# Down projection of a streaming-encoder block: activation parts side by side, one 512-column matmul with w_hi

## The diff under test

The high and low parts of the activation lie side by side for each k, 256 tokens each. For each weight tile, `w_hi` is multiplied with both at once, 512 columns into a whole PSUM bank, and `w_lo` with the high part alone, 256 columns into the second half of the bank. A group now takes four banks, one for each output tile; the groups alternate between banks 4 to 7 and 0 to 3. Both halves of each bank are added to the residual, in two rounds of two additions. Waits for free banks follow the new order. (A new semaphore `x_part` is declared for the first round.)

```diff
--- before.py
+++ after.py
@@ -200,7 +200,8 @@
         fdw = at("fdw", [2 * H, 8, T], offset=64 * K1)
         idle_in = at("idle_in", [P, COLS], BF16, offset=72 * K1)
         mixHi, mixLo = at("mixHi", [P, KD, T], F32R, 0), at("mixLo", [P, KD, T], F32R, 16 * K1)
-        actHi, actLo = at("actHi", [P, FT, T], F32R, 0), at("actLo", [P, FT, T], F32R, 4 * FT * T)
+        act_parts = at("act_parts", [P, FT, 2, T], F32R, 0)
+        actHi, actLo = act_parts[:, :, 0, :], act_parts[:, :, 1, :]
         top[0] = 8 * FT * T
         gate_in = at("gate_in", [P, 2, 2, T + 4])
         gate_out = at("gate_out", [P, 2, T])
@@ -320,7 +321,7 @@
 
             return [(kk, m, first and kk == 0, last and kk == 1) for kk in range(2) for m in range(MT)]
 
-        down_banks = (SET_B, SET_D, SET_C, SET_A)
+        DOWN_BANKS = ((4, 5, 6, 7), (0, 1, 2, 3))
 
         def multiply_group(pe, n, g, c, only=(0, 1), between=None):
             opHi, opLo = {"h": (hHi, hLo), "mix": (mixHi, mixLo), "p": (pHi, pLo)}[g.operand]
@@ -865,13 +866,21 @@
                 n0 = n_down + g * KDN
 
                 def chunk(j, q, first=False, last=False):
-                    at_ = (lambda t, k: t[:, 2 * j + k, :]) if isinstance(q, int) else \
-                        (lambda t, k: t[:, bass.ds(q * (2 * RING) + (2 * j + k), 1), :])
-                    return multiply(pe, n0 + j, lambda k: at_(actHi, k), lambda k: at_(actLo, k),
-                                    pair_tiles(first, last), down_banks[g], q)
+                    n = n0 + j
+                    pe.wait_ge(w_lo_made, n + RING * q + 1)
+                    for i, (k, m, start, stop) in enumerate(pair_tiles(first, last)):
+                        both = act_parts[:, 2 * j + k, :, :] if isinstance(q, int) else \
+                            act_parts[:, bass.ds(q * (2 * RING) + (2 * j + k), 1), :, :].rearrange("p a b t -> p (a b) t")
+                        bank = DOWN_BANKS[g % 2][m]
+                        hi, lo = (w[:, n % RING, i * P:(i + 1) * P] for w in (w_hi, w_lo))
+                        pe.matmul(ps[:, bank, :], hi, both, start=start, stop=False, skip_group_check=True)
+                        mm = pe.matmul(ps[:, bank, T:2 * T], lo, both[:, 0, :], start=False, stop=stop, skip_group_check=True)
+                    return mm.then_inc(w_used, 1)
 
 
                 pe.wait_ge(ffn_lo, 2 * (NG - 1) if g == 0 else 2 * NG)
+                if g >= 2:
+                    pe.wait_ge(*evacuated[f"dn{g - 2}"])
                 for j in range(2):
                     chunk(j, 0, first=j == 0)
                 with pe.Fori(0, KDN // RING - 1) as q:
@@ -900,14 +909,14 @@
                 i = n // GROUP
                 if g.name[:2] == "pg" and c == 0:
                     if i < 2:
-                        pe.wait_ge(*evacuated[f"dn{i}"])
+                        pe.wait_ge(*evacuated["dn2"])
                         if i == 1:
                             pe.wait_ge(root_made, 3)
                     else:
                         pe.wait_ge(ple_sig, TT * (i - 1))
                 if g.name[:2] == "pp":
                     if i == 0:
-                        pe.wait_ge(*evacuated["dn2"])
+                        pe.wait_ge(*evacuated["dn3"])
                     else:
                         pe.wait_ge(ple_mul, TT * i)
                 if g.name == "pg0":
@@ -1178,6 +1187,18 @@
                     k = MT * i + 2 * b
                     dve.tensor_tensor(xT[:, k:k + 2, :], ps[:, banks[b], :].rearrange("p (a t) -> p a t", a=2),
                                       xT[:, k:k + 2, :], ALU.add).then_inc(x_new, 1)
+
+            def add_down(g):
+
+                banks = DOWN_BANKS[g % 2]
+                for half in range(2):
+                    for b in range(2):
+                        k = MT * g + 2 * b
+                        part = ps[:, banks[2 * b]:banks[2 * b] + 2, half * T:(half + 1) * T]
+                        if half:
+                            dve.wait_ge(x_part, 2 * g + b + 1)
+                        dve.tensor_tensor(xT[:, k:k + 2, :], part, xT[:, k:k + 2, :],
+                                          ALU.add).then_inc(x_new if half else x_part, 1)
 
             def stats(norm):
                 dve.wait_ge(root_made, norm + 1)
@@ -1556,7 +1577,7 @@
                         ffn_steps(c, 2 * (NG - 1), 0, n_down)
                     elif c == LEAD:
                         dve.wait_ge(w_used, n0)
-                        add_to_residual(2, g - 1, down_banks[g - 1])
+                        add_down(g - 1)
                         for k in range(MT * (g - 1), MT * g):
                             make_h(2, k, par_ple)
                 with dve.Fori(0, (KDN - peeled) // RING) as q:
@@ -1587,7 +1608,7 @@
                 make_lo(dve, n_ple + n)
                 if n == LEAD:
                     dve.wait_ge(w_used, n_ple)
-                    add_to_residual(2, NDN - 1, down_banks[NDN - 1])
+                    add_down(NDN - 1)
                     for k in range(MT * (NDN - 1), KD):
                         make_h(2, k, par_ple)
                 if n == STATS2_AT + LEAD - 1:
```

More of the change, by code:

```diff
@@ L245, in build @@
             sem, ("par_turned", "par_copied", "p_turned", "p_hi_made", "p_lo_made"))
-        x_turned, x_new = sem("x_turned"), sem("x_new")
+        x_turned, x_new, x_part = sem("x_turned"), sem("x_new"), sem("x_part")
         h_hi_made, h_lo_made = sem("h_hi_made"), sem("h_lo_made")
```

## What the kernel has to compute

```python
h = rmsnorm(x, ffn_norm_w[i])
g, up = jnp.split(h @ w_gate_up[i], [D_FF], axis=-1)      # D_FF = 5632
g = causal_dwconv(g, ffn_conv_w[i], ffn_conv_b[i])
x = x + (jax.nn.silu(g) * up) @ w_down[i]

h = rmsnorm(x, ple_norm_w[i])
gate = jax.nn.sigmoid(h @ w_ple_gate[i])
x = x + gate * (p[i] @ w_ple_proj[i])
return rmsnorm(x, final_norm_w)
```

## The kernel as it stood

| | |
|---|---|
| time, median of 3 runs | 1289.56 us (1288.95 to 1289.57) |
| span of the profiled execution | 1287.8 us |
| TensorE matmul busy | 1270.0 us (99%) |
| TensorE weight load busy | 1223.6 us (95%) |
| VectorE busy | 843.5 us (65%) |
| ScalarE busy | 601.8 us (47%) |
| HBM traffic | 176 GB/s over the span |
| TensorE's share of the chain that ended last | 96% |

### Its profile

How to read it: one execution, slowest core, us unless ns; L and a number is a source line. 1 busy time by engine, 2 the same in 40 slices (tenths; PEclk the granted TensorE clock), 3 DMA queues, 4 the chain that set the end, 5 groups by cost and what they waited for, 6 DMA issues and landing times.

```text
span 1287.8 us, 25067 instructions
## 1 busy us (share of the span) xinstructions
PE 1270.0 (99%) x9952; PEld 1223.6 (95%) x9952; DVE 843.5 (65%) x1068; ACT 601.8 (47%) x771; POOL 81.9 (6%) x80
## 2 busy tenths in 40 slices
PE   8999999999999999999999999999999999999997
PEld 6999998789999999999999999999999999999885
DVE  7898778678677666756665665676665464646554
ACT  4444555556444443444443444443444343434555
POOL 7100000001212100000000000000001010101000
PEclk9999999999999999999999999999999999999999
DMA  7465555434656566666666666666555656566662
GB/s 234 146 194 168 168 147 148 128 100 132 198 174 201 182 181 184 188 182 179 181 182 184 186 180 180 180 182 186 184 185 176 196 164 211 167 208 198 200 191 98
DMA packets 122052, 227.05 MB, mean 176 GB/s; under 512 B 11488, under 2 KB 12548, under 8 KB 121860
## 3 DMA queue, kind: packets, MB, share of 16 engines
q1 hardware_dynamic: 121988, 226.15, 57.9%
HBM read 224.03 MB, written 2.10 MB: 176 GB/s over the span
## 4 chain that ended last, share of the span: by engine, by line
PE 96%; DVE 2%; DMA 0%; ACT 0%; issue 0%; SPq 0%; ACTq 0%; DVEq 0%
PE ps L314 27%; PE ps L315 27%; PE ps L316 27%; PE ps L341 4%; PE ps L343 4%; PE ps L342 4%; DVE hLo L1172 1%; PE ps L727 1%; DVE w_lo L299 1%; PE ps L730 1%; PE ps L771 1%; PE ps L754 0%; PE ps L784 0%; PE ps L741 0%; DMA w_raw<-in_w_in 0%; PE ps L769 0%
## 5 line engine op out<-in xcount | busy, mean ns | idle before, releaser
L299 DVE TENSOR_TENSOR w_lo<-w_raw,w_hi 128x1024 fp32r<-128x1024 f32 x413 | 508.1, 1235 | 366.5 <-ACT w_hi L294 363.7
L294 ACT ACTIVATE w_hi<-w_raw 128x1024 fp32r<-128x1024 f32 x413 | 436.4, 1058 | 538.9 <-PE ps L316 495.1
L314 PE MATMUL ps<-hHi,w_hi 128*128 128x256 f32 x1984 | 565.4, 285 | 6.1 <-DVE hLo L1172 6.1
L315 PE MATMUL ps<-hLo,w_hi 128*128 128x256 f32 x1984 | 562.0, 283 | 0.0
L316 PE MATMUL ps<-hHi,w_lo 128*128 128x256 f32 x1984 | 562.0, 283 | 0.0
L314 PEld LDWEIGHTS ps<-hHi,w_hi 128*128 128x128 f32 x1984 | 380.9, 192 | 7.7 <-DVE hLo L1172 7.6
L315 PEld LDWEIGHTS ps<-hLo,w_hi 128*128 128x128 f32 x1984 | 381.0, 192 | 0.0
L316 PEld LDWEIGHTS ps<-hHi,w_lo 128*128 128x128 f32 x1984 | 380.9, 192 | 0.0
L314 PE MATMUL ps<-actHi,w_hi 128*128 (+1 forms) x704 | 196.9, 280 | 0.0
L316 PE MATMUL ps<-actHi,w_lo 128*128 (+1 forms) x704 | 196.9, 280 | 0.0
L315 PE MATMUL ps<-actLo,w_hi 128*128 (+1 forms) x704 | 196.9, 280 | 0.0
(11 more groups left out here) (233 smaller groups left out, 1000.7 us busy)
## 6 DMA issues: line engine op xcount, KB each, us to landing
w_raw<-in_w_gate_up SPq DMA_DIRECT2D x176, 512.0 KB, 4.0
w_raw<-in_w_in SPq DMA_DIRECT2D x88, 512.0 KB, 3.7
w_raw<-in_w_down SPq DMA_DIRECT2D x88, 512.0 KB, 4.6
w_raw<-in_w_out SPq DMA_DIRECT2D x32, 512.0 KB, 4.9
w_raw<-in_w_ple_gate SPq DMA_DIRECT2D x32, 512.0 KB, 4.7
w_raw<-in_w_ple_proj SPq DMA_DIRECT2D x4, 512.0 KB, 5.7
out_x<-out_tok SPq DMA_DIRECT2D x8, 256.0 KB, 3.1
xtok<-in_x SPq DMA_DIRECT2D x3, 512.0 KB, 8.2
```

Source lines behind the costliest of these rows:

```text
L294: act.activation(parts(n)[0], w_raw[:, n % RING, :], ACT.Copy).then_inc(w_hi_made, 1)
L299: dve.tensor_tensor(lo, w_raw[:, n % RING, :], hi, ALU.subtract).then_inc(w_lo_made, 1)
L314: pe.matmul(dst, hi, opHi(k), start=start and m % 2 == 0, stop=False, skip_group_check=True)
L315: pe.matmul(dst, hi, opLo(k), start=False, stop=False, skip_group_check=True)
```

## Measured

New time over old: 0.998, so close to no change.

The changed kernel took 1286.71 us (median of 13 runs, 1286.20 to 1286.92), the kernel before 1289.21 us beside it (13 runs, 1288.90 to 1289.57). The ratio is 0.998 with a 95% interval of 0.9972 to 0.9988, so it is 2.5 us faster.

The account below looks back on a forecast made before the run. The prediction took TensorE to bound the down projection: 6.3 ns saved on each of 704 pairs, 4.4 us in all, with the added additions off the path. It forecast 1285.0 us, 8 times in 10 within 1281.8 to 1288.0.

Parts of the forecast that it names:

- TensorE bounds the stage, and the saving is on the path.: Down projection: TensorE and its weight loads busy 60.00 of 60 us; all 4.4 us saved lies on the path setting the end.
- The size of the pair's saving: Down projection, per weight tile and k: 350.7 ns becomes 227.5 + 116.9 = 344.4 ns, saving 6.3 ns x 704 = 4.4 us.
- The reason for it, that a wide matmul costs less than two narrow ones.: Down projection: one 512-column matmul at 227.5 ns, read in the last stage, replaces two 256-column ones at 116.9 ns each.
- What is added is off the path: Four group boundaries: two more additions lengthen each by about 1.4 us on VectorE; about 2 us of slack remain.
- The strongest way to end slower: Additions delay splits or hLo tiles, TensorE stands about 1.5 us per boundary, width saves nothing: 1295 us; slower by over 0.2%: 0.06.

## Review

### Why the prediction was right in direction and too large

The main cause of the result: a 512-column matmul with `w_hi` alternating with a 256-column one with `w_lo` takes 346.7 ns where three of 256 columns took 352.0. Over 704 pairs that is 3.7 us. With narrow matmuls put back in the new layout the stage lasted 247.7 us as before and the kernel took 1290.0 us; with the standstills removed by moving a weight split the kernel took 1285.4 us, 3.75 us under the kernel before. In the changed kernel standstills of TensorE gave back 1.1 us, and about 2.5 us were left (1289.21 to 1286.71 us).

- **TensorE bounds the stage, and the saving is on the path.** Right. TensorE was busy 60.00 of 60 us before and after at a granted clock of 1.00.
- **The size of the pair's saving: 6.3 ns, 4.4 us.** Mis-sized: 5.3 ns, 3.7 us. The wide matmul's 227.5 ns was read in the last stage, where weights are the moving operand; in the down projection it took 229.2. The 116.9 ns of the narrow one came from dividing 60 us by the instructions that a window counts (60 over 513.5 is 116.8), and a window also counts those that only overlap its edges. By the stage's first and last start it was 117.3, and the distance of 0.94 us over eight, which the prediction also had, gives 117.5. The two errors partly cancelled.
- **The reason for it, that a wide matmul costs less than two narrow ones.** True only in this order. With the same matmuls in the order wide, wide, narrow, narrow a pair took 351.7 ns and the kernel 1289.6 us in one run; in a stream of wide ones alone one took 234.3 ns, as much as two narrow ones (234.7). The prediction carried a cost from one stream to another, and that the changed kernel happens to alternate the widths was luck: in the other order the same reasoning would have given 4.4 us where 0.2 were there.
- **"What is added is off the path", with 2 us of slack at the last boundary.** This is the step that failed. The two further additions took 1.20 us (2.48 instead of 1.28), and TensorE stood for 0.78 us at the last boundary and 0.3 us inside the stage. The slack at the last boundary was 0.6 us before the change, less than the two further additions take. The prediction counted TensorE's four chunks from where VectorE began to add (1177.8 us), though TensorE had gone on to the last stage at 1175.3. Its 2 us also come out only if the split takes about 1.2 us, while the first split behind the hLo tiles took 1.77. In the kernel before:

```profile
L299 DVE TENSOR_TENSOR w_lo<-w_raw,w_hi x4: 1210/1213/1768, 1183.8 to 1187.8; 128x1024 fp32r<-128x1024 f32 x4
```

```profile
1175.29 0.39 PE L341 MATMUL ps<-w_hi,hHi 128*128 128x512 f32 x1
...
1186.17 0.39 PE L341 MATMUL ps<-w_hi,hHi 128*128 128x512 f32 x1
```

The split was done at 1183.84 + 1.77 = 1185.6 us and TensorE began the fifth chunk at 1186.2. Between the split's end and TensorE's start lie another 0.15 us (1181.65 + 1.76 = 1183.41 to 1183.56 us in the changed kernel), so that 1.20 - 0.6 + 0.15 makes the standstill. With only one round of additions (the second halves of the banks left out of the residual) the kernel took 1285.35 us; with all four additions but the split moved ahead of two hLo tiles, 1285.44 us.

- **The strongest way to end slower: 1.5 us of standstill at each of four boundaries and no gain from width, 1295 us.** Its mechanism did act, at 0.78 us once, 0.15 us twice and nothing at one boundary, while the wide matmul did save. With narrow matmuls in the new layout, so without the saving, it showed as 1290.0 us.

The Trainium skill, "TensorE: Matmul & The Clock Gate", section "Back-to-back issue gap", gives columns / 2.4 GHz plus about 2.5 ns as the gap of an isolated matmul, and about 131 ns for 512 columns in a sustained stream. By the isolated gap, an estimate, the pair would save 2.5 ns, 1.8 us. The trace agrees with neither: 512 columns took 226.7 to 234.3 ns here, and over columns / 2.4 GHz a narrow one here carries 10.7 ns, a wide one in a stream of wide ones 21.0, and the pair in the changed kernel 26.7.

### What to carry to other kernels

Before taking a matmul's cost from another stage, measure it in the order in which it will run: here merging two matmuls into one wide one saved 5.3 ns when it alternated with a narrow one and 0.3 ns when the same work was ordered differently. Work added to an engine that is 55% busy isn't free if it stands in front of the next thing that the bounding engine waits for; count the slack from where the bounding engine begins the work that it still has in hand, with the duration of the very instruction, and put the urgent producer first. Take the cost of an instruction in a stream from its first and last start, not from a window's count.

### What the hardware showed that was not expected

- A matmul's overhead over its columns isn't a constant. From start to start, 256 columns took 117.3 ns in the down projection and 120.0 ns in the feed-forward's first projection (`w_gate_up`) at the same granted clock of 1.00; 512 columns took 226.7 ns each in the first four chunks of the last stage of the kernel before, where weights are the moving operand and all matmuls are wide, and 234.3 in the down projection with only wide ones. Why alternation of widths saves 5 ns wasn't found. The new layout and banks don't save by themselves: narrow matmuls in them took 117.3 ns. `w_lo` isn't what makes a wide one dear: without it wide ones took 234.1 ns. Nor is it the number of weight loads, which fell from 2112 to 1408: in the order wide, wide, narrow, narrow they are 1408 too, and the pair took 351.7 ns. An effect of the order of banks that shows with mixed widths alone isn't excluded.
- The split that ended the standstill took 1.77 us instead of 1.21 while GpSimd had an addition of 0.80 us under way, and with the split moved ahead of two hLo tiles 2.06 us beside two others of 1.04 and 2.16 us. In the changed kernel:

```profile
L300 DVE TENSOR_TENSOR w_lo<-w_raw,w_hi x4: 1210/1214/1761, 1181.6 to 1185.6; 128x1024 fp32r<-128x1024 f32 x4
```

```profile
1181.52 0.80 POOL L621 TENSOR_TENSOR sumsq<-sumsq 128x256 f32<-128x256 f32 x1
```

The addition ends at 1182.32, 0.67 us after the split's start at 1181.65, and the split is 0.55 us longer than its sisters. The Trainium skill, "SBUF — State Buffer", section "SBUF: two separate sides", says that a VectorE instruction with two SBUF inputs and a GpSimd one that reads SBUF exclude each other on a shared pair of ports; the overlap agrees with it, but it isn't shown as the cause, as no run took GpSimd's work away.
